# Reciprocal roots of late head and output norms: logarithm and exponential on ScalarE in place of a power on Pool

### What is the reference?

```python
def rmsnorm(x, gain):
    x32 = x.astype(jnp.float32)
    y = x32 * lax.rsqrt(jnp.mean(x32 * x32, axis=-1, keepdims=True) + EPS)
    return (y * gain.astype(jnp.float32)).astype(x.dtype)

def merge_heads(o_gla, o_diff, gate, gla_gain, diff_gain, lam_init, w_out_l):
    bsz, n = gate.shape[0], gate.shape[1]
    og = rmsnorm(o_gla.astype(gate.dtype), gla_gain).reshape(bsz, n, GLA_WIDTH)
    od = (rmsnorm(o_diff, diff_gain) * (1.0 - lam_init)).reshape(bsz, n, DIFF_WIDTH)
    o = jnp.concatenate([og, od], axis=-1) * jax.nn.silu(gate)
    return jnp.einsum('blm,md->bld', o, w_out_l)
...
    xs = xs + gt[:, None, :] * merge_heads(...)
y_prompt = rmsnorm(xp, final_gain)
y_sample = rmsnorm(xs, final_gain)
```

### What does the change do?

The root of the first six head norms in the order (`POOL_ROOTS = 6`: those of GLA) stays on Pool. For the other eight, Pool's addition of EPS and power of -0.5 are taken out, and ScalarE computes exp(-0.5 ln(sum + EPS)) at the item `hp`. The roots of the six output row tiles are computed the same way, on ScalarE, directly behind their sum of squares. Small tiles for the logarithm are added, and waits for the root go to a helper that picks the right semaphore.

```diff
@@ -333,6 +333,8 @@
         rsh = [z0.take([128, 4], F32) for _ in range(2)]
         fss = [z0.take([128, 1], F32) for _ in range(2)]
         frs = [z0.take([128, 1], F32) for _ in range(2)]
+        lnr = [z0.take([128, 4], F32) for _ in range(2)]
+        lnf = [z0.take([128, 1], F32) for _ in range(2)]
         dd = [z0.take([128, 4, 4], F32) for _ in range(3)]
         D0 = z0.take([128, 4], F32)
 
@@ -482,6 +484,15 @@
         OPS = [it for it in ORDER if it[0] == "op" and it[1] < 4 or it[0] == "oq"]
         ONO = {it[1]: i + 1 for i, it in enumerate(OPS)}
         PNO = {p: i for i, p in enumerate(POSTS)}
+
+        POOL_ROOTS = 6
+
+        def root_done(e, n):
+            if n < POOL_ROOTS:
+                e.wait_ge(sem("rsh"), n + 1)
+            else:
+                e.wait_ge(sem("rshA"), n - POOL_ROOTS + 1)
+
 
         STORES = [it for it in ORDER if it[0] in ("dp", "dv") and it[1] < 4]
         SNO = {it: i for i, it in enumerate(STORES)}
@@ -919,6 +930,16 @@
                         A.wait_ge(sem("od"), NTH[("ap", T // 2, 3)])
                         ins = a.activation(out=junk2[i], in_=od[T // 2][:, T % 2].rearrange("p h v -> p (h v)"), func=AF.Square, scale=128.0 ** -0.5)
                     ins.then_inc(sem("hsq"), 1)
+                elif k == "hp" and PNO[it[1:]] >= POOL_ROOTS:
+
+                    n = PNO[it[1:]]
+                    i = n % 2
+                    c = 2 if it[1] == "s" else 4
+                    A.wait_ge(sem("red"), n + 1)
+                    A.wait_ge(*EV[("hp",) + POSTS[n - 2]])
+                    w = A.step(a.activation(out=lnr[i][:, 0:c], in_=ssq[i][:, 0:c], func=AF.Ln, bias=epsb, scale=1.0))
+                    A.wait_ge(A.own, w)
+                    a.activation(out=rsh[i][:, 0:c], in_=lnr[i][:, 0:c], func=AF.Exp, scale=-0.5).then_inc(sem("rshA"), 1)
                 elif k == "ot":
                     _, T, half = it
                     pv = psb(it).rearrange("p (h t) -> p h t", h=4)
@@ -947,6 +968,12 @@
                     if NTH[it] > 2:
                         A.wait_ge(sem("frs"), NTH[it] - 2)
                     a.activation(out=junk3, in_=xn[T % 2], func=AF.Square, scale=D ** -0.5, accum_out=fss[T % 2]).then_inc(sem("fsq"), 1)
+                    A.wait_ge(sem("fsq"), NTH[it])
+                    if NTH[it] > 2:
+                        A.wait_ge(sem("yn"), NTH[it] - 2)
+                    w = A.step(a.activation(out=lnf[T % 2], in_=fss[T % 2], func=AF.Ln, bias=epsb, scale=1.0))
+                    A.wait_ge(A.own, w)
+                    a.activation(out=frs[T % 2], in_=lnf[T % 2], func=AF.Exp, scale=-0.5).then_inc(sem("frs"), 1)
 
 
         def dve():
@@ -1168,7 +1195,7 @@
                     i = n % 2
                     V.wait_ge(sem("hsq"), n + 1)
                     if n >= 2:
-                        V.wait_ge(sem("rsh"), n - 1)
+                        root_done(V, n - 2)
                     c = 2 if T == "s" else 4
                     v.tensor_reduce(out=ssq[i][:, 0:c], in_=junk2[i][:, 0:c * 128].rearrange("p (h v) -> p h v", h=c), axis=AX.X,
                                     op=ALU.add).then_inc(sem("red"), 1)
@@ -1176,7 +1203,7 @@
                     _, T, half = it
                     n = PNO[(T, half)]
                     i = n % 2
-                    V.wait_ge(sem("rsh"), n + 1)
+                    root_done(V, n)
                     if T == "s":
                         V.wait_ge(sem("od"), NTH[("ap", 2, half)])
                         ins = v.tensor_tensor(out=on1[i][:, 0:2, :], in0=od[2][:, :, half, :], in1=rsh[i][:, 0:2].unsqueeze(2).to_broadcast([128, 2, 128]), op=ALU.mult)
@@ -1305,7 +1332,7 @@
                     G_.wait_ge(sem("hg"), 1)
                     g_ = Gt[:, T, nb * 512:(nb + 1) * 512].rearrange("p (h v) -> p h v", h=4)
                     p.tensor_tensor(out=g_, in0=g_, in1=hg[:, nb:nb + 1, :].to_broadcast([128, 4, 128]), op=ALU.mult).then_inc(sem("G"), 1)
-                elif k == "hs":
+                elif k == "hs" and PNO[it[1:]] < POOL_ROOTS:
                     n = PNO[it[1:]]
                     i = n % 2
                     G_.wait_ge(G_.own, c_half)
@@ -1315,15 +1342,6 @@
                     c = G_.step(p.tensor_scalar(out=ssq[i], in0=ssq[i], scalar1=EPS, scalar2=None, op0=ALU.add))
                     G_.wait_ge(G_.own, c)
                     p.tensor_tensor(out=rsh[i], in0=ssq[i], in1=mhalf, op=ALU.pow).then_inc(sem("rsh"), 1)
-                elif k == "fs":
-                    T = it[1]
-                    i = T % 2
-                    G_.wait_ge(sem("fsq"), NTH[it])
-                    if NTH[it] > 2:
-                        G_.wait_ge(sem("yn"), NTH[it] - 2)
-                    c = G_.step(p.tensor_scalar(out=fss[i], in0=fss[i], scalar1=EPS, scalar2=None, op0=ALU.add))
-                    G_.wait_ge(G_.own, c)
-                    p.tensor_tensor(out=frs[i], in0=fss[i], in1=mhalf[:, 0:1], op=ALU.pow).then_inc(sem("frs"), 1)
                 if it in WLAST[0:5] and WLAST.index(it) + 3 < len(WJOBS):
                     load_weights(WLAST.index(it) + 3)
                 if it == ("dv", 11):
```

### What does the profiler show before the change?

One profiled execution on the slowest core, in us unless ns is written; L12 is line 12 of the kernel. 1 busy time (PEld: TensorE's weight loads), 2 busy tenths in 40 slices (PEclk: granted clock), 3 DMA queues, 4 the chain that ended last, 5 costly groups with the idle time before them and its releaser, 6 DMA issues.

```text
span 306.4 us, 4981 instructions; the slowest of 8 cores (300.0 to 306.4 us)
## 1 busy us (share of the span) xinstructions
PE 222.8 (73%) x1591; PEld 115.5 (38%) x1613; DVE 168.1 (55%) x294; ACT 134.1 (44%) x221; POOL 88.9 (29%) x112
## 2 busy tenths in 40 slices
PE   0015113599998998999957998989988878689820
PEld 0003101266445453545523544344443534445400
DVE  0003305954386243739999587454882646747563
ACT  0053023653572264556822262715653936943411
POOL 8600000000000323434784362703741311530303
PEclk9998555599999999999995999978999899969995
DMA  6999999999950176300931831907807904302403
GB/s 154 205 167 158 214 233 153 145 194 225 163 161 0 14 125 99 75 36 34 167 41 37 126 116 44 157 8 213 129 3 104 165 7 139 139 2 70 187 22 137
DMA packets 27838, 35.00 MB, mean 114 GB/s; under 512 B 4831, under 2 KB 21410, under 8 KB 27812
## 3 DMA queue, kind: packets, MB, share of 16 engines
q0 software_dynamic: 20032, 17.33, 41.4%
q1 hardware_dynamic: 7780, 17.34, 18.0%
HBM read 46.22 MB, written 5.77 MB: 170 GB/s over the span
## 4 chain that ended last, share of the span: by engine, by line
PE 47%; DMA 20%; DVE 16%; issue 8%; ACT 4%; POOL 3%; DVEq 1%; SPq 0%; ACTq 0%; POOLq 0%
PE psb L519 45%; DMA arena<-wmod 8%; DMA arena<-xT 6%; DMA arena<-wout 6%; DVE arena L972 3%; PE psb L762 2%; DVE arena L1240 1%; DVE arena L1122 1%; POOL arena L1317 1%; DVE arena L1235 1%; DVE arena L1096 1%; DVE arena L1219 1%; DVE arena L1245 1%; ACT arena L940 1%; DVE arena L1135 1%
## 5 line engine op out<-in xcount | busy, mean ns | idle before, releaser
L519 PE MATMUL psb<-arena 128*128 128x512 bf16 (+9 forms) x1335 | 204.7, 308 | 66.8 <-ACT arena L802 31.4
L519 PEld LDWEIGHTS psb<-arena 128*128 128x128 bf16 (+3 forms) x1357 | 99.4, 101 | 165.9 <-issue 99.3
L940 ACT ACTIVATE arena<-psb 128x1024 bf16<-128x1024 f32 x32 | 32.3, 1031 | 15.2 <-PE psb L519 15.2
L1258 POOL DMA_DIRECT2D arena<-win x6 | 5.4, 910 | 93.9 <-PE psb L519 93.9
L762 PE MATMUL psb<-arena 128*128 128x129 bf16 x256 | 22.4, 238 | 4.9 <-ACT arena L940 2.7
L972 DVE TENSOR_TENSOR arena<-arena 128x512 f32<-128x512 f32 x24 | 14.7, 685 | 17.9 <-ACT arena L811 17.9
L762 PEld LDWEIGHTS psb<-arena 128*128 128x128 bf16 x256 | 16.7, 106 | 12.5 <-issue 12.5
L1307 POOL TENSOR_TENSOR arena<-arena 128x512 f32<-128x512 f32 x12 | 16.6, 1386 | 15.2 <-DVE arena L1096 15.2
L1291 POOL TENSOR_TENSOR arena<-arena 128x512 bf16<-128x512 f32 (+1 forms) x12 | 14.2, 1196 | 23.4 <-DVE arena L1082 23.4
L966 DVE TENSOR_TENSOR arena<-arena 128x1024 bf16<-128x1024 f32 x3 | 3.7, 1225 | 28.9 <-DMA arena<-xT 28.9
L866 ACT CAST arena<-psb 128x512 bf16<-128x512 f32 x12 | 7.1, 590 | 24.1 <-PE psb L519 24.1
(11 more groups left out here) (107 smaller groups left out, 227.2 us busy)
## 6 DMA issues: line engine op xcount, KB each, us to landing
arena<-win POOLq DMA_DIRECT2D x7, 1024.0 KB, 46.5
arena<-xT SPq DMA_DIRECT2D x6, 1024.0 KB, 13.4
arena<-wmod POOLq DMA_DIRECT2D x6, 1024.0 KB, 20.5
arena<-xtm SPq DMA_DIRECT2D x6, 512.0 KB, 3.3
arena<-wout POOLq DMA_DIRECT2D x2, 1024.0 KB, 14.5
yp<-arena SPq DMA_DIRECT2D x4, 512.0 KB, 3.0
ndk<-arena SPq DMA_DIRECT2D x4, 256.0 KB, 2.0
ndv<-arena SPq DMA_DIRECT2D x4, 256.0 KB, 2.4
```

The source lines that it names most:

```text
L519: return nc.tensor.matmul(out, lhsT=lhsT, rhs=rhs, start=start, stop=stop)
L940: a.activation(out=E[n % 4], in_=psb2(it), func=AF.Exp, scale=SCALE_ATT).then_inc(EV[it][0], 1)
```

### What were the times without the change?

| | |
|---|---|
| time before, median of 3 runs | 307.44 us (306.67 to 308.97) |
| the profiled execution, its own time | 307.41 us |
| span of its slowest core (cores: 300.0 to 306.4 us) | 306.4 us |
| TensorE (PE) busy | 222.8 us, 73% |
| VectorE (DVE) busy | 168.1 us, 55% |
| ScalarE (ACT) busy | 134.1 us, 44% |
| Pool busy | 88.9 us, 29% |
| the chain that ended last | PE 47%, DMA 20%, DVE 16%, issue 8%, ACT 4%, Pool 3% |
| Pool power of a head root, L1317 | x14, 15.3 us busy, mean 1095 ns |
| Pool addition ahead of it, L1315 | x14, 3.4 us busy, mean 245 ns |

### What did the forecast say?

The wout load sets the end until about 247 us, then TensorE, ScalarE and VectorE passing work round. +0.7 - 1.1 - 0.9 - 0.3 = -1.6 us, perhaps +0.2 for the load: 307.4 to 306.0 us, range 303.8 to 308.2.

### What happened to the run time?

Slower: a run takes 0.65% more time than it did.

The changed kernel took 309.29 us (median of 20 runs, 306.18 to 312.89) against 307.33 us for the kernel before beside it (median of 20). The ratio is 1.0065, 95% interval 1.0042 to 1.0088: about 2.0 us slower. Timed again later, it was 1.0074 (1.0041 to 1.0107).

A forecast was written before the change was run, and what follows sets the result against it.

The forecast's parts named there:

- The wait for wout hides the load and the first two roots: At about 241 us, the logarithm's table load and first two roots hide behind the wout wait; perhaps +0.2 us.
- A root takes ScalarE about 0.55 us: Each moved root: logarithm, exponential and hand-offs on ScalarE, estimated from one small activation of 0.19 us.
- One load of 1.28 us, and no more: First logarithm behind the tanh needs one 1.28 us table load; none further if one set holds all functions.
- The middle costs 0.7 us net: Around 257 to 265 us, roots push score exponentials back about 1.5 us; VectorE's shorter waits return most: net +0.7 us.
- The last head root gives 1.1 us, and an earlier row root 0.3: At the end, VectorE's 1.81 us head-root wait falls to about 0.7 (-1.1); the 1.62 us wait at 285 us gives 0.3.
- The last row roots give 0.9 us: At the kernel's end, where VectorE waits 0.89 us for the last row root, the chain shortens by about 0.9 us.
- The strongest way to the other side: In-order ScalarE stands at roots until VectorE's reductions finish, scores and TensorE wait, load shows fully; +1.3 +3 -2, about 309.7 us.

### Why was the prediction wrong?

The forecast was 306.0 us, 1.4 us faster (a sum of -1.6 us, with 0.2 us kept back for the table load); the kernel became 2.0 us slower (ratio 1.0065, interval 1.0042 to 1.0088). The main cause: ScalarE works in order, and the table load and the roots stand there ahead of work that TensorE waits for, at two places, ahead of the first output tile (2.15 us longer in the mean of the cores) and ahead of the last score exponentials (0.63 us); behind both gaps TensorE's clock fell on some cores as well. With the load moved into an idle stretch and four row roots put back on Pool, and nothing else changed, the kernel took 0.9889 of the time before (0.9854 to 0.9924) instead of 1.0074 beside it on the same chip: these two pieces, with the clock falls behind them, account for the whole loss.

- **The wait for wout hides the load and the first two roots.** The forecast put this at nothing, or 0.2 us. This step failed, and it was the largest. The 17.10 us wait for wout was read from the slowest core alone; it stands in the chain of three of the eight cores before, and the other five had no such cover. The stretch from the first square of a context head to the first output tile grew from 10.30 to 12.45 us in the mean, and the cover was also too short: the two cores that waited longest for wout took 11.36 and 11.56 us before, and no core of the changed kernel took less than 11.77. Load, logarithm and exponential stand in one line on ScalarE (1.28, 0.29, 0.20 us), with the scaling on VectorE and the transposes on TensorE behind them. On the three cores where the clock held, that stretch took 11.77 us, against 9.8 before on most cores that did not wait for wout: the 2.0 us of ScalarE's delay. On four of the other five it took 12.6 to 12.9 us, with the granted clock at 1.2 GHz for a while behind an idle TensorE (1.69 us on one of them, where the mean from 242 to 246 us is 0.57); the fifth took 13.3. With the load made early the stretch was 10.41 us in the mean. A table load put at the same place with all roots left on Pool gave 10.49, some 0.7 us over the 9.8: the load hurts most in one line with the roots.
- **A root takes ScalarE about 0.55 us.** Right for a head root: a logarithm took 0.29 us, an exponential 0.20, and the next instruction started 0.52 us behind the logarithm's start. Too small for a row root: with the wait for its sum of squares ahead of them, each moved the next score exponential by about 0.75 us. From the first row square to the next head's square it took 7.44 us instead of 5.96, 1.5 us for two roots. The Trainium skill's page "ScalarE: Activation LUTs", section "What ACT_TABLE_LOAD costs", gives an activation with a bias read from a tile some 93 ns more than one with constants. The logarithm has such a bias and the trace agrees, 294 against 204 ns for the exponential; the logarithm of a constant that loaded the table early, without such a bias, took 0.20 us.
- **One load of 1.28 us, and no more.** Right: one more load, 1,283 ns. The same section of the Trainium skill gives the load that time too, and adds about 1,380 ns of drain. Here none is seen: the exponential before ended at 237.50 us, the load began at 237.53 and the logarithm at 238.82.
- **The middle costs 0.7 us net.** From the first row square to the sum of tile 2 the mean fell by 0.3 us instead (21.81 to 21.53), but this compares different clocks. In the kernel before, the one core whose clock was granted in full took 20.56 us, and the seven at 0.84 to 0.85 took 21.46 to 22.50; the changed kernel took 21.3 us on seven of eight cores, at 0.84 to 0.92. Against the core at full clock that is 0.8 us more: 1.5 us for two row roots, less 0.7 us behind them (14.60 to 13.89 us). So the size forecast is borne out there, by one core, and the gain in the mean is against cores at the lower clock. With the row roots of the context tiles on Pool the stretch took 20.91 us in the mean.
- **The last head root gives 1.1 us, and an earlier row root 0.3.** This failed too: the stretch from the sum of tile 3 to that of tile 4 grew by 0.63 us in the mean. VectorE's wait for the last head root did fall from 1.81 to 0.91 us, but TensorE was meanwhile at the matmuls of the last two output tiles, and only the 0.82 us that it waited behind them was to be had. The two row roots ahead of the last score exponential took most of that back: TensorE's wait for it grew from 1.27 to 2.05 us, and the four cores where the clock held took 12.73 us, against 12.93 on all before. On the other four the clock fell to half for a while in the matmuls behind, and they took 14.3 to 14.4 us. With the four row roots on Pool all cores took 12.03 us, and the clock held.
- **The last row roots give 0.9 us.** Right: from the last sum to the end of the last scaling it took 4.64 instead of 5.57 us.

Summed over the cores' means: +2.15 (ahead of the first output tile) -0.28 (the middle) +0.63 (around the last score exponentials) -0.93 (the last row roots) = +1.6 us, where the times say 2.0 (1.3 to 2.7). Had all cores taken what those took on which the clock held (11.77 us in the first stretch, 12.73 in the third), the first would be 0.7 and the third 0.8 us shorter in the mean, and the sum about nothing. By this estimate ScalarE's delays used up what the change gained, and the clock falls behind them made it a loss.

The strongest way to the other side, which the forecast priced at 309.7 us, named the load in full and the scores waiting behind the roots; that is near what happened. It did not name the clock, so that its number came so close to 309.29 us is in part luck. Its other part, ScalarE standing at head roots until VectorE's sums are done, did not matter: ScalarE's rows show 1.2 us of such idle time over eight head roots, all of it at the last, which has no scores behind it.

What stays open: why the clock falls on some cores behind the longer gaps and not on others. That the gaps bring it is shown by the runs that took them away. Also open is why the load alone, with the roots on Pool, costs only about half of its 1.28 us.

### What carries over to other kernels?

A wait that hides an addition must be checked on every core, since the time is that of whichever ends last: a cover that three of eight cores have, for 0.3 to 1.8 us, cannot be counted on. Moving small work to an engine that works in order costs what stands behind it in line; give such work the slots with nothing behind, and load its table in an idle stretch with a dummy call (here worth 2.0 us in the stretch ahead of the first output tile). Before a shorter wait is counted as gain, see whether TensorE stands idle there: behind 1.81 us of VectorE's waiting TensorE stood idle for 0.82.

### What did the runs show of the hardware?

TensorE's granted clock answered to under a microsecond more of waiting. With 1.27 us of idle ahead of the last scores (the kernel before) it stayed at full or nearly so (0.97 to 1.00) in the stretch behind on all eight cores, and at full on all eight in each of the three runs with the row roots of the context tiles on Pool; with 2.05 us it fell from 2.4 to 1.2 GHz on four, four and three of eight cores in three profiled runs, and cost 1.7 us (12.73 to 14.4). Ahead of the first output tile it was alike: with the table load and the roots in line on ScalarE, TensorE stood idle for 1.54 to 2.84 us ahead of the first head's transposes, and the clock fell behind that on five, seven and eight of eight cores in three profiled runs; with the load made early the idle was at most 1.28 us and the clock held on all sixteen cores of two runs. The length of this one wait does not settle it: the clock held behind 2.46 us on one core and fell behind 1.64 us on another. A like spread stands in the stretch between the first row norm and the sum of tile 2: before, a core whose clock was granted at 1.00 from 256 to 271 us took 14.60 us from the second latent head's square to that sum, cores at 0.77 to 0.87 took 15.5 to 16.5. That the clock alone sets it there is not shown: seven cores of the changed kernel took 13.9 us, at 0.84 to 0.92 from the first row norm to that sum.
